# Sample decode attention: from one batch group at a time to staged pairs with two buffers

**Profiler page.** How to read it: one execution, slowest core, us unless ns; L and a number is a source line. 1 busy time by engine, 2 the same in 40 slices (tenths; PEclk the granted TensorE clock), 3 DMA queues, 4 the chain that set the end, 5 groups by cost and what they waited for, 6 DMA issues and landing times.

```text
span 3957.6 us, 63744 instructions; the slowest of 8 cores (3933.9 to 3957.6 us)
## 1 busy us (share of the span) xinstructions
PE 3253.2 (82%) x20448; PEld 1751.1 (44%) x20448; DVE 1991.8 (50%) x4621; ACT 1218.2 (31%) x3180; POOL 290.0 (7%) x422
## 2 busy tenths in 40 slices
PE   2899999949958999995895899998595799995875
PEld 2644444424415555553451545554252545443332
DVE  2245656544551565655455156666355256654454
ACT  2123333322231333333223133333223133332222
POOL 0000000000041000000003100000003100000000
PEclk8988999969978999997897899999796899997888
DMA  5222222212202222221220233232130233332212
GB/s 131 57 43 38 43 38 43 38 28 38 43 1 47 49 43 46 46 45 34 35 49 1 47 54 54 49 54 40 36 55 6 42 59 60 55 55 39 43 36 82
DMA packets 66167, 178.39 MB, mean 45 GB/s; under 512 B 6912, under 2 KB 29120, under 8 KB 64224
## 3 DMA queue, kind: packets, MB, share of 16 engines
q0 software_dynamic: 39456, 143.08, 21.9%
q1 hardware_dynamic: 24736, 24.68, 2.0%
q10 hardware_dynamic: 1648, 6.54, 0.5%
HBM read 307.48 MB, written 13.93 MB: 81 GB/s over the span
## 4 chain that ended last, share of the span: by engine, by line
PE 60%; DVE 15%; ACT 8%; DMA 7%; issue 7%; DVEq 1%; ACTq 0%; POOL 0%; SPq 0%; POOLq 0%
PE ps L423 36%; PE ps L853 14%; ACT sb_scr L950 3%; PE ps L681 2%; DVE sb_Sp L654 2%; DVE sb_scr L947 2%; ACT sb_Sp L664 2%; DMA y<-sb_mixT 2%; DVE sb_negm L660 1%; PE ps L643 1%; DVE sb_scr L575 1%; DVE sb_scr L579 1%; PE ps L694 1%; ACT sb_scr L572 1%; DMA sb_mixT<-xin 1%
## 5 line engine op out<-in xcount | busy, mean ns | idle before, releaser
L423 PE MATMUL ps<-sb_hi,sb_wbuf 128*128 128x512 bf16 (+9 forms) x9728 | 1856.4, 349 | 85.7 <-DVE sb_mixT L529 80.9
L423 PEld LDWEIGHTS ps<-sb_hi,sb_wbuf 128*128 128x128 bf16 x9728 | 868.1, 100 | 983.7 <-issue 253.3
L664 ACT ACTIVATE sb_Sp<-sb_Sp,sb_negm 128x257 f32<-128x257 f32 x608 | 310.1, 510 | 1020.1 <-DVE sb_negm L660 991.5
L853 PE MATMUL ps<-sb_mixT,sb_wbuf 128*128 128x512 bf16 (+1 forms) x3072 | 575.9, 340 | 2.8 <-DVE sb_mixT L823 2.8
L853 PEld LDWEIGHTS ps<-sb_mixT,sb_wbuf 128*128 128x128 bf16 x3072 | 275.9, 98 | 276.3 <-issue 21.1
L654 DVE SCALAR_TENSOR_TENSOR sb_Sp<-sb_dm,ps 128x256 f32<-128x256 bf16 x608 | 256.5, 422 | 99.5 <-PE ps L643 36.6
L669 DVE RECIPROCAL sb_rden<-sb_den 128x2 f32<-128x2 f32 x304 | 50.4, 166 | 455.5 <-ACT sb_Sp L664 400.3
L374 POOL DMA_DIRECT2D sb_wbuf<-win x208 | 110.4, 531 | 2288.4 <-PE ps L423 959.4
L671 DVE TENSOR_SCALAR sb_Sp<-sb_Sp,sb_rden 128x256 f32<-128x256 f32 x608 | 215.4, 354 | 68.2 <-DVE sb_Sp L671 3.2
L864 ACT CAST sb_hi<-sb_scr 128x512 bf16<-128x512 f32 (+4 forms) x192 | 102.4, 533 | 473.5 <-DVE sb_scr L861 473.5
L685 ACT CAST sb_PTsb<-ps 128x512 bf16<-128x512 f32 x304 | 176.7, 581 | 210.5 <-PE ps L681 208.7
(11 more groups left out here) (119 smaller groups left out, 2785.7 us busy)
## 6 DMA issues: line engine op xcount, KB each, us to landing
sb_wbuf<-win POOLq DMA_DIRECT2D x208, 512.0 KB, 5.2
sb_wbuf<-wout POOLq DMA_DIRECT2D x64, 512.0 KB, 5.2
y<-sb_mixT SPq DMA_DIRECT2D x32, 256.0 KB
sb_mixT<-xin SPq DMA_DIRECT2D x6, 1024.0 KB
sb_mixT<-xin ACTq DMA_DIRECT2D x6, 1024.0 KB, 6.2
sb_scr<-ck SPq DMA_DIRECT2D x16, 128.0 KB
sb_scr<-cv SPq DMA_DIRECT2D x16, 128.0 KB
kws<-ck SPq DMA_DIRECT2D x4, 496.0 KB
```

The costliest lines, as they stand in the source:

```text
L423: OP("pe", lambda h, slot=slot, kc=kc, s=s, n=n, bank=bank: h.matmul(ps[bank][:, 0:n], lhsT=wbuf[slot][:, kc, :], rhs=hi[:, kc, s:s + n], ...
L664: OP("act", lambda h, e=e, r=r: h.activation(out=Sp[r][:, e, :], in_=Sp[r][:, e, :], func=AF.Exp, bias=st_negm[r][:, e:e + 1], scale=1.0, ...
L853: OP("pe", lambda h, kc=kc, s=s, n=n, bank=bank, slot=slot: h.matmul(ps[bank][:, 0:n], lhsT=wbuf[slot][:, kc, :], rhs=mixT[:, kc, s - 128: ...
```

**Timings so far.**

| what | value |
|---|---|
| time, without the profiler | 3943.64 us |
| time of the profiled execution | 3959.16 us |
| its span on the slowest core | 3957.6 us (cores 3933.9 to 3957.6) |
| busy: TensorE, VectorE, ScalarE | 3253.2 us (82%), 1991.8 us (50%), 1218.2 us (31%) |
| mean granted TensorE clock, core 2 | 0.896 |

**Computes.**

```python
def sample_window_attention(q, k_new, v_new, cache_k, cache_v, sinks):
    kk = jnp.concatenate([cache_k, k_new], axis=1)     # 128 + 4 rows
    vv = jnp.concatenate([cache_v, v_new], axis=1)
    ...
    o = sink_attention(q, kk, vv, dist, mask, sinks)   # 4 KV heads, 4 query heads each
    return o.reshape(n, t, ATT_DIM), kk[:, -WINDOW:], vv[:, -WINDOW:]

# a layer, for prompts and samples alike
mix = concat(o_att * silu(g_a), o_conv * silu(g_c))
x = layer_norm(ALPHA * x + mix @ w_out, ln_g, ln_b)
```

**Patch.** The loop body is cut in three: sA (load, key transpose, scores, softmax), sB (transpose of the probabilities and their copies), sC (value product and gate). Group bb uses buffer set bb % 2. The three are emitted in a staggered order. The arithmetic is the same, and so are the instructions apart from their addresses. The buffers vsb and ksT_r lie in qbuf, which the prompt attention no longer needs by then; bank ps[6] is still shared by the key transposes and the probability transposes.

```diff
-            for bb in range(4):
-                DMA("sp", lambda h, l=l, bb=bb: h.dma_start(out=kst, in_=ckd[l, bb]), w=[b_kst])
-                DMA("sp", lambda h, l=l, bb=bb: h.dma_start(out=vst, in_=cvd[l, bb]), w=[b_vst])
-                OP("dve", lambda h: h.tensor_copy(out=vs_bf[:, :], in_=vst), r=[b_vst], w=[b_vsbf])
+            def sA(bb, l=l):
+                rr = bb % 2
+                kst_r = zr[rr][:, 0:256]
+                vst_r = zr[rr][:, 256:512]
+                vsb = qbuf[0][:, rr * 256:(rr + 1) * 256]
+                ksT_r = qbuf[1][:, rr * 264:(rr + 1) * 264].rearrange("p (k s) -> p k s", k=2)
+                Ss_r = Spf[1 + rr][0:16, 0:532].rearrange("p (g s) -> p g s", g=4)
...
+                DMA("sp", lambda h: h.dma_start(out=kst_r, in_=ckd[l, bb]), w=[b_zr[rr]])
+                DMA("sp", lambda h: h.dma_start(out=vst_r, in_=cvd[l, bb]), w=[b_zr[rr]])
+                OP("dve", lambda h: h.tensor_copy(out=vsb, in_=vst_r), r=[b_zr[rr]], w=[b_vsbf2[rr], b_q[0]])
                 for kc2 in range(2):
                     OP("pe", lambda h, kc2=kc2: h.transpose(out=ps[6][:, kc2 * 128:(kc2 + 1) * 128],
...
+                OP("act", lambda h: h.copy(out=ksT_r[:, :, 0:128], in_=ps[6][:, 0:256].rearrange("p (k s) -> p k s", k=2)),
+                   r=[b_ps[6]], w=[b_ksT2[rr], b_q[1]])
+                OP("dve", lambda h: h.tensor_copy(out=ksT_r[:, :, 128:132], in_=kT[:, :, NP + bb * 4:NP + bb * 4 + 4]),
+                   r=b_kT, w=[b_ksT2[rr], b_q[1]])
...
+            def sB(bb, l=l):
...
                 for g in range(4):
-                    OP("pe", lambda h, g=g: h.transpose(out=ps[6][:, 256 + g * 16:256 + (g + 1) * 16], in_=Ss[:, g, 0:128],
+                    OP("pe", lambda h, g=g: h.transpose(out=ps[6][:, 256 + g * 16:256 + (g + 1) * 16], in_=Ss_r[:, g, 0:128],
                                                         identity=idf[0:16, 0:16]),
...
+                OP("act", lambda h: h.copy(out=PTs2[:, rr, :, :], in_=ps[6][:, 256:320].rearrange("p (g q) -> p g q", g=4)),
+                   r=[b_ps[6]], w=[b_PTs2[rr]])
...
+            def sC(bb, l=l):
+                rr = bb % 2
+                vsb = qbuf[0][:, rr * 256:(rr + 1) * 256]
+                ob = OB[rr]
...
+            for fn_, bb_ in ((sA, 0), (sA, 1), (sB, 0), (sC, 0), (sA, 2), (sB, 1), (sC, 1), (sA, 3), (sB, 2), (sC, 2), (sB, 3), (sC, 3)):
+                fn_(bb_)
```

More of the change, by code:

```diff
@@ L285, in build_program @@
         cmask = sb("cmask", [128, 512], BF16)
-        vs_bf = sb("vs_bf", [128, 256], BF16)
-        ksT = sb("ksT", [128, 2, 132], BF16)
         qs = sb("qs", [128, 4, 2, 16], BF16)
[L289 to L294, removed]
+        s_negm2 = sb("s_negm2", [16, 8], F32)
+        s_den2 = sb("s_den2", [16, 8], F32)
+        s_rden2 = sb("s_rden2", [16, 8], F32)
+        PTs2 = sb("PTs2", [128, 2, 4, 16], BF16)
+        PT22 = sb("PT22", [4, 2, 4, 16], BF16)
         vnew_bf_t = sb("vnew_bf", [4, 4, 256], BF16)
@@ L336, in build_program @@
         b_out = Buf()
+        b_vsbf2 = [Buf(), Buf()]; b_ksT2 = [Buf(), Buf()]; b_sst2 = [Buf(), Buf()]; b_PTs2 = [Buf(), Buf()]
         _STOPPED[0] = False
@@ L759, in build_program @@
             ckpt(5 + 10 * l)
-            for bb in range(4):
-                DMA("sp", lambda h, l=l, bb=bb: h.dma_start(out=kst, in_=ckd[l, bb]), w=[b_kst])
-                DMA("sp", lambda h, l=l, bb=bb: h.dma_start(out=vst, in_=cvd[l, bb]), w=[b_vst])
-                OP("dve", lambda h: h.tensor_copy(out=vs_bf[:, :], in_=vst), r=[b_vst], w=[b_vsbf])
+            def sA(bb, l=l):
[5 more added lines that the diff above has]
+                Ss_r = Spf[1 + rr][0:16, 0:532].rearrange("p (g s) -> p g s", g=4)
+                bS = b_Sp[1 + rr]
+                ng = s_negm2[:, rr * 4:(rr + 1) * 4]
+                dn = s_den2[:, rr * 4:(rr + 1) * 4]
+                rd = s_rden2[:, rr * 4:(rr + 1) * 4]
+                DMA("sp", lambda h: h.dma_start(out=kst_r, in_=ckd[l, bb]), w=[b_zr[rr]])
+                DMA("sp", lambda h: h.dma_start(out=vst_r, in_=cvd[l, bb]), w=[b_zr[rr]])
+                OP("dve", lambda h: h.tensor_copy(out=vsb, in_=vst_r), r=[b_zr[rr]], w=[b_vsbf2[rr], b_q[0]])
@@ L764, in build_program @@
                 for kc2 in range(2):
                     OP("pe", lambda h, kc2=kc2: h.transpose(out=ps[6][:, kc2 * 128:(kc2 + 1) * 128],
[L766 to L769, removed]
@@ L770, in build_program @@
-                OP("dve", lambda h, bb=bb: h.tensor_copy(out=ksT[:, :, 128:132], in_=kT[:, :, NP + bb * 4:NP + bb * 4 + 4]),
-                   r=b_kT, w=[b_ksT])
+                                                            in_=kst_r[:, kc2 * 128:(kc2 + 1) * 128], identity=idf[:, :]),
+                       r=[b_zr[rr], b_const], w=[b_ps[6]], sig=(kc2 == 1))
+                OP("act", lambda h: h.copy(out=ksT_r[:, :, 0:128], in_=ps[6][:, 0:256].rearrange("p (k s) -> p k s", k=2)),
+                   r=[b_ps[6]], w=[b_ksT2[rr], b_q[1]])
@@ L772, in build_program @@
+                OP("dve", lambda h: h.tensor_copy(out=ksT_r[:, :, 128:132], in_=kT[:, :, NP + bb * 4:NP + bb * 4 + 4]),
+                   r=b_kT, w=[b_ksT2[rr], b_q[1]])
                 for g in range(4):
                     kc2, e = divmod(g, 2)
-                    bk = 4 + kc2
                     bk = 4 + e
-                    OP("pe", lambda h, g=g, kc2=kc2, e=e, bk=bk, bb=bb: h.matmul(
+                    OP("pe", lambda h, kc2=kc2, e=e, bk=bk: h.matmul(
                         ps[bk][0:16, kc2 * 132:(kc2 + 1) * 132],
@@ L778, in build_program @@
                         lhsT=qs[e * 64:(e + 1) * 64, bb, kc2, :],
-                        rhs=ksT[e * 64:(e + 1) * 64, kc2, :], start=True, stop=True),
-                       r=[b_qs, b_ksT], w=[b_ps[bk]], sig=True)
+                        rhs=ksT_r[e * 64:(e + 1) * 64, kc2, :], start=True, stop=True),
+                       r=[b_qs, b_ksT2[rr], b_q[1]], w=[b_ps[bk]], sig=True)
                 for g in range(4):
@@ L784, in build_program @@
                     OP("dve", lambda h, g=g, kc2=kc2, bk=bk: h.tensor_tensor(
-                        out=Ss[:, g, 0:132], in0=ps[bk][0:16, kc2 * 132:(kc2 + 1) * 132],
+                        out=Ss_r[:, g, 0:132], in0=ps[bk][0:16, kc2 * 132:(kc2 + 1) * 132],
                         in1=dms[:, g, :], op=ALU.add),
-                       r=[b_ps[bk], b_const], w=[b_Ss])
-                OP("dve", lambda h, l=l: h.tensor_copy(out=Ss[:, :, 132:133], in_=sinkrow[:, l * 4:(l + 1) * 4].rearrange("p (g o) -> p g o", o=1)),
-                   r=[b_const], w=[b_Ss])
@@ L790, in build_program @@
-                OP("dve", lambda h: h.tensor_reduce(out=s_negm[:, :], in_=Ss[:, :, :], axis=AX.X, op=ALU.max, negate=True),
-                   r=[b_Ss], w=[b_sst])
+                       r=[b_ps[bk], b_const], w=[bS])
+                OP("dve", lambda h: h.tensor_copy(out=Ss_r[:, :, 132:133], in_=sinkrow[:, l * 4:(l + 1) * 4].rearrange("p (g o) -> p g o", o=1)),
+                   r=[b_const], w=[bS])
+                OP("dve", lambda h: h.tensor_reduce(out=ng, in_=Ss_r[:, :, :], axis=AX.X, op=ALU.max, negate=True),
+                   r=[bS], w=[b_sst2[rr]])
@@ L792, in build_program @@
                 for g in range(4):
[L793 to L796, removed]
+                    OP("act", lambda h, g=g: h.activation(out=Ss_r[:, g, :], in_=Ss_r[:, g, :], func=AF.Exp,
+                                                          bias=ng[:, g:g + 1], scale=1.0, accum_out=dn[:, g:g + 1]),
+                       r=[bS, b_sst2[rr]], w=[bS, b_sst2[rr]])
@@ L797, in build_program @@
+                OP("dve", lambda h: h.reciprocal(out=rd, in_=dn), r=[b_sst2[rr]], w=[b_sst2[rr]])
                 for g in range(4):
-                    OP("dve", lambda h, g=g: h.tensor_scalar(out=Ss[:, g, 0:132], in0=Ss[:, g, 0:132],
-                                                             scalar1=s_rden[:, g:g + 1], scalar2=None, op0=ALU.mult),
-                       r=[b_Ss, b_sst], w=[b_Ss])
+                    OP("dve", lambda h, g=g: h.tensor_scalar(out=Ss_r[:, g, 0:132], in0=Ss_r[:, g, 0:132],
+                                                             scalar1=rd[:, g:g + 1], scalar2=None, op0=ALU.mult),
+                       r=[bS, b_sst2[rr]], w=[bS])
@@ L801, in build_program @@
+            def sB(bb, l=l):
+                rr = bb % 2
+                Ss_r = Spf[1 + rr][0:16, 0:532].rearrange("p (g s) -> p g s", g=4)
+                bS = b_Sp[1 + rr]
                 for g in range(4):
-                    OP("pe", lambda h, g=g: h.transpose(out=ps[6][:, 256 + g * 16:256 + (g + 1) * 16], in_=Ss[:, g, 0:128],
+                    OP("pe", lambda h, g=g: h.transpose(out=ps[6][:, 256 + g * 16:256 + (g + 1) * 16], in_=Ss_r[:, g, 0:128],
                                                         identity=idf[0:16, 0:16]),
-                       r=[b_Ss, b_const], w=[b_ps[6]], sig=False)
@@ L805, in build_program @@
```

(26 more changed lines are left out.)

**Forecast.** The prediction took the sample decode stage to be bound by latency; 3.4 + 2.7 + 2.7 = 8.8 us a layer, some 35 us over four layers, takes 3944 to 3959 us to 3909 to 3924; predicted 3913 us, range 3888 to 3940.

**Outcome.** Faster: a run takes 0.89% less time than it did.

The change made the kernel faster by 0.9%: the ratio of its time to the time before is 0.9911, with a 95% interval of 0.9889 to 0.9933. The executions compared have medians of about 3917 us (after) and 3950 us (before).

The account below looks back on a forecast made before the run.

Parts of the forecast that it names:

- latency: Sample decode stage, 51 us in layer 0: no engine busy for half of it; chained short instructions hand over between engines.
- The loads: In the sample decode stage: not what is waited for, apart from the first in each layer, about 4 us.
- The first load's wait: In the sample decode stage: one DMA wait per layer, about 4 us, which the change leaves where it is.
- The seams: Between a layer's four groups: handovers come 3.4, 2.7 and 2.7 us earlier, saving 8.8 us a layer.
- The last group: At the end of each layer's stage: it drains as before, with no saving.
- One for one: Stage to kernel end: 8.8 us saved a layer, some 35 us for four layers, 0.9% of the span.
- The granted clock at the start of the projection: Output projection behind the stage: clock of 0.81 in its first 13 us, ramp expected unchanged.
- The way it could have been slower: Each of 16 passes pays 1.8 us of scaling for extra queue order: 29 us slower, about 3973 us; no separate chance given.

**Why the prediction was right.**

**The main cause.** The sample attention stage is a chain of short instructions handed from engine to engine, in series with the rest of the layer, and it runs once for each of four groups (sequences). The kernel became 0.9% faster because the new order of emission lets one group's drain (transpose of the probabilities, their copies, value product, gate multiply) run beneath the next group's scores and softmax. With the same buffers in the old order the kernel took 0.9995 times the time before (0.9983 to 1.0006). With the new order it took 0.9911 (0.9889 to 0.9933).

**What bounds the stage.** The prediction called it latency. No engine was busy for more than 17.13 of its 51 us, and the changed stage has 16.86 us of the same VectorE work in 42 us. The Trainium skill, in "Perfetto Trace Analysis", section "Identifying the Most-Contended Engine", says to optimize the engine with the highest occupancy first, with the warning that busy time is a poor measure of how close TensorE is to its limit. By busy time over the whole span that engine is TensorE, at 82%; in this stage TensorE was busy for 10.94 of 51 us, and the gain came from the waits between engines, so a reading over the whole span would not have led here.

**The loads.** The prediction left them out of the sum, since VectorE waited only for the first value load of each layer, and the change left that wait alone. That held: with the new order and one single load buffer the ratio was 0.9901 (0.9878 to 0.9923), as with two. The first load's wait was put at about 4 us a layer, which is the time from its issue to the cast (4.4 us); VectorE's idle time there was 9.6 us in layer 0, before the change and after, and 5.2 us of it passed before the load was even issued, behind the stores of the convolution state. The four layers' idle times come to some 39 us, as much as the whole change won. Whether the load can be issued earlier was not tried. The Trainium skill, in "Trainium Kernel Development and Optimization", section "Best Practices", advises double-buffering to overlap DMA with compute. Here all loads but the first of a layer were overlapped already. The second buffers that the new order can't do without are, by the program's order, those of the scores and of the cast values, which group 1 writes before group 0's are used up. They gained nothing without that order; whether the other second buffers are needed was not tried.

**The seams, 3.4 + 2.7 + 2.7 us forecast.** A seam is where one group hands over to the next; it is measured from one group's key copy, VectorE's last step before the scores, to the next group's. These were 11.33 us apart. After the change they are 7.60, 8.54 and 8.55 us apart in layer 0, so the seams gave 3.7 + 2.8 + 2.8. The mechanism at each was the one forecast. At the first, VectorE goes on to the next group as soon as it has scaled this one; the key copy came 0.13 us after the scaling's end (838.31 and 838.44), where 0.4 us had been allowed, since the value cast starts before the scaling's last instruction ends. At the others, ScalarE takes the probability copies right behind the exponentials (844.00) instead of waiting 2.72 us for them. With the new order only within pairs of groups the intervals were 7.60, 11.33 and 7.59 us, so each seam carries its own price.

**The last group.** Nothing follows whose work could cover its drain, so its part was forecast to stay, and did: from the last key copy to the projection it took 11.1 and 10.8 us in layers 0 and 1 before, 11.4 and 10.8 us after.

**One for one.** The stage shrank by 37.4 us over four layers (185.6 to 148.2 on core 2) where 35 were forecast, and the end moved by some 35 us. With the sample attention left out wholly, the stretch in front of the projection lost 225.8 us and the kernel 236.7 us. No loss to a new wait or a lower clock shows. The granted clock at the start of the projection was forecast to stay as it was: in its first 13 us in layer 0 it was 0.81 before and 0.87 after, and the four projections took 641.8 and 639.9 us.

**The way it could have been slower.** The prediction named one: that the extra order on each queue costs 1.8 us in each of 16 passes (a group in a layer), 29 us in all. The time went the other way. The extra order costs nothing at the second and third seam because the value product of the earlier group ends as the scaling of the later one does: in layer 0 the last value product ends at 845.65 and the four scalings at 845.89, and the gate multiply starts at 845.82. The shared PSUM bank does no harm, since TensorE is through with the transposes of the probabilities long before their copies can start (839.76 and 844.00 in layer 0). This was seen in the trace of the changed kernel, and not tried by itself.

**What to carry to other kernels.**

Where engines take their work in order and a stage has little work per step, list for each engine what stands in the queue in front of each wait: the gain of staggering is the wait that another group's work can fill, and it can be summed seam by seam from one timeline of the old order. A second set of buffers permits the overlap and does not make it: check that the order of emission puts other work in front of the wait. Look also at the wait that opens the stage: here it was as long as all that the overlap won. And price such a stage by its share of the span first. Its 186 us here are 4.7% of 3950, so a fifth off it is 0.9% in the end.

**What the runs showed of the hardware that was not expected.**

The pause of TensorE cost a little more than its own length. With the sample attention left out, the four projections behind it took 634.3 us instead of 641.8 (on all eight cores 633.4 to 635.3 instead of 639.7 to 641.8), and in layers 1 to 3 their slowest matmul was 379 ns long; before, some took 631 ns behind a stage in which the granted clock was 0.50 (1.2 GHz). Layer 0 still had matmuls of 631 ns. A pause that is shorter but not gone gave little of this: 639.9 us with the change.
